# A sparse-attention layer on eight cores: hT ahead of the ties' comparison, zc's tanh and head 3's values earlier, the right output half in two banks, and a wait of GpSimd dropped

## The chip, the cores and the metric

The kernel runs as one program on all 8 cores of one Trainium2 chip. Each core computes 128 of the 1024 rows of the output; nothing is exchanged between cores, but every core needs the keys and values of all rows before its own, and all eight do the full-width work. The time is that of the device in microseconds, of the slowest core, a median over executions. The profile shows one execution, with a span for each core.

## The reference

One layer: RMS norm of x, one input projection, a gated three-tap convolution on 512 channels, sparse attention with 8 heads of 64, an output projection, RMS norm and the residual.

```python
xn = rms_norm(x, norm_pre_g[l])
proj = jnp.einsum("bsd,dp->bsp", xn, w_in[l])
h, b_gate, c_gate, z_conv, q, k, v, z_attn, q_idx, k_idx, w_idx = jnp.split(proj, split_idx, axis=-1)
y_conv = b_gate * conv3_causal(c_gate * h) * silu(z_conv)
score = sum_h w_idx * relu(q_idx . k_idx)          # over the keys of this row's chunk and before
_, sel = lax.top_k(score, 256)                     # softmax attention over these keys only
y_attn = softmax(q . k[sel] / 8) . v[sel] * silu(z_attn)
y = jnp.einsum("bsm,md->bsd", jnp.concatenate([y_conv, y_attn], axis=-1), w_out[l])
x = x + rms_norm(y, norm_post_g[l])
```

## The kernel before

Every weight comes in "units" of 128x1024 fp32 (512 KB), numbered in the order of use. A unit is used in two parts: ACT rounds it to fp32r (hi, `round_unit`, L901), GpSimd subtracts that from the raw unit (lo, `split_unit`, L509), and PE adds hi.hi, hi.lo and lo.hi (`three`, L587 to L589). Two units (26, 27) and the convolution's (12 to 19) are used whole, without a split. Units lie in a ring of places in SBUF; the queue of SP loads the next unit into a place when PE has released it.

Each engine has its own program, an order written out by hand; engines meet through semaphores alone. In time there are these stages.

1. To 118 us: keys, indexer keys and queries, the queries q, the values v. Beside it, from about 60 us, DVE and ACT find each row's 256th score: a search over bits in 32 steps, DVE counting in one half of the row and ACT in the other.
2. 118 to about 133 us: PE computes the convolution's h and c columns (`conv_unit`, L681; named W1.0 to W1.3 and W2.0 to W2.3 in the list `PE_STEPS`). Meanwhile DVE ends the search: which scores equal the bound (mE, L1251), a running count of these (the scan mC, L1254), how many are needed (need, L1256), the comparison of the ties with that (mE again, L1259), and the mask (bias, L1262, a minimum of mE and the table adm2). Then come hT (L1118, `scale_h`: h from PSUM times a row's scale, into SBUF) and u = c * hT (L1272). GpSimd ends its work on the keys (KH, KL, L530 and L532; KL is two SBUF inputs like a split) and then splits units 20 and on; before the second of these, unit 21, it waits for the mask.
3. To about 171 us, the heads. S0 to S3 are the scores of two heads each (L833, into banks 0 and 1, 2 and 3, or 5 and 6); DVE masks them and finds the maximum (m0 to m7, L1290), ACT exponentiates (e0 to e7, L1037), PE transposes (T0 to T7, L844), ACT and DVE write the transposed head in two parts (t, L1043; p, L1302), PE multiplies by the values (O0 to O7, L859, with a transpose of the gate for odd heads, L864), ACT copies a part of the result (other, L1049), and DVE sums it and, for odd heads, gates it (o, L1309 to L1318, five operations). Between the heads stand the projections za, zc and B (W3, W4, W5, units 20 to 31, all in bank 7). ACT takes tanh of za and zc (ta and tc, L1030, L1034), DVE forms ga and gz from tanh and bank 7 (L1275, L1278), then gz times B (gb, L1282); Y transposes gz (L869) and yq multiplies it with the convolution (L1326 to L1334).
4. The output projection: F0 to F5 (units 32 to 37) and G0, G1 (the last two units, left and right half), into banks 0 and 1. F0 to F3 read the convolution's part, the others the heads' part; heads 6 and 7 come last (O7). Then ACT squares each half (L1061), DVE multiplies it with the gains (oS, L1352), ACT takes the square root, DVE the reciprocal and the last product with the residual (L1359), and two queues store.

What sets the order around the change:
- S0 waits for hT (it overwrites banks 0 and 1, where h lay); W3.0 waits for u, since bank 7 and banks 4 to 7 held c; S1 waits for m0 and m1, which wait for the mask.
- W5.0 waits for gz, as both use bank 7.
- O4 waits for head 3's gated result (yTl of the step o3), since it overwrites bank 4; F0 for the first half of yq.
- m7 waits for T4, since it overwrites the buffer that T4 reads.
- GpSimd's splits are, in order, 20, 21, 22, 23, 24, 25, the convolution (L569 to L573), 28 to 39.
- The load of unit 26 waits for the mask, and what is behind it in SP's queue with it; unit 26 is used at W4.2.

Of the kernel before, what the change touches and what calls it, by code (L numbers as in the profile page):

```python
# [24 lines left out]
ALU = mybir.AluOpType  # L25
ACT = mybir.ActivationFunctionType
# [4 lines left out]
P = 128  # L31
SEQ, DM = 1024, 1024
TILES = SEQ // P
KB = DM // P
HALF = 512
CHUNK = 64
TOPK = 256
HEADS, HD = 8, 64
# [12 lines left out]
EPS = 1e-6  # L51
# [46 lines left out]
def steps(text):  # L98

    names = [(word.rstrip(".0123456789"), word) for word in text.split()]  # L100
    return [(name, *(int(n) for n in word[len(name):].split(".") if n)) for name, word in names]
# [6 lines left out]


PE_STEPS = steps("""W1.0 W1.1 W1.2 W1.3 W2.0 W2.1 W2.2 W2.3 S0 W3.0 W3.1 S1 T0 W3.2 W3.3 T1 O0 W4.0 W4.1 S2 T2 O1 W4.2 W4.3 T3 O2  # L110
W5.0 W5.1 S3 W5.2 T4 W5.3 O3 T5 Y O4 F0 F1 T6 O5 F2 T7 F3 O6 F4 O7 F5 G0 G1""")

ACT_STEPS = steps("""h21 h22 h23 h24 e0 e1 h25 t0 e2 ta e3 t1 g0 g1 o0 h28 t2 o1 e4 g2 h29 e5 tc t3 g3 o2 h30 h31 h32 h33 e6 g4 g5
t4 e7 o3 h34 t5 h35 o4 g6 h36 t6 h37 o5 g7 h38 t7 h39 o6 o7""")

DVE_STEPS = steps("""u m0 m1 m2 p0 m3 r0 r1 ga p1 o0 r2 m4 p2 r3 o1 m5 gz p3 r4 o2 r5 m6 m7 p4 gb o3 r6 yq p5 o4 p6 r7 o5 p7 o6 o7""")

POOL_UNITS = tuple(n for n in range(20, 40) if n not in PLAIN_UNITS)
CONV_AFTER = 25
# [8 lines left out]
IDX_BANKS = (2, 5, 6)  # L134
K_BANK = (3, 5, 0, 3)
CONV_BANK = {H_BLOCK: 0, C_BLOCK: 4}
LOGITS = [(h, n) for h in range(IH) for n in range(2)]


def build(nc, t_in, out):  # L140
# [16 lines left out]
    with ctx:  # L157

        xh, X, _ = place("xh", [P, KB, SEQ], F32R)
        xl, o_xl, x_end = place("xl", [P, KB, SEQ], F32R)  # L160
        xraw, _, _ = place("xraw", [P, KB, SEQ], F32, o_xl)
        KH, o_KH, _ = place("KH", [P, PAIRS, SEQ], F32R)
        KL, o_KL, _ = place("KL", [P, PAIRS, SEQ], F32R)
        rotG, _, _ = place("rotG", [P, SEQ], F32, o_KH + (PAIRS - 1) * 4 * SEQ)
        rotX, _, _ = place("rotX", [P, SEQ], F32, o_KH + (PAIRS - 2) * 4 * SEQ)
        Kf, _, _ = place("Kf", [P, PAIRS, SEQ], F32, o_KL)
# [3 lines left out]
        VP, o_V, _ = place("VP", [P, TILES, HEADS, 2, HD], F32R)  # L170
# [35 lines left out]
        def small(name, n):  # L206
            return place(name, [P, n], F32)[0]
# [11 lines left out]
        cnt, below, ge, cm, cand = (small(n, 1) for n in ("cnt", "below", "ge", "cm", "cand"))  # L219
        need, minus = small("need", 1), small("minus", 1)  # L220
        nmax, rsum, rinv = small("nmax", HEADS), small("rsum", HEADS), small("rinv", HEADS)
        sso, stdo, rstdo = small("sso", 4), small("stdo", 1), small("rstdo", 1)
        r1, r2 = small("r1", HEADS * RH), small("r2", HEADS * RH)


# [91 lines left out]

        x_first = first_a[:, X_A], first_b[:, X_B]
        rest = slice(2 * FIRST, 2 * HALF)

        def junk_of(step):

# [32 lines left out]
        def unit_lo(n):  # L355
            a = place_of(n)
            return wlo[:, a, :] if a < RING else more_lo[a - RING][:]

        def unit_hi(n):
            a = place_of(n)  # L360
            return whi[:, a, :] if a < RING else more_hi[a - RING][:]
# [135 lines left out]
        def _(pool):  # L497
# [75 lines left out]
                g.tensor_tensor(cv[:], cv[:], cv2[:], ALU.add).then_inc(done, 1)  # L573

            for n in POOL_UNITS:
                if n == POOL_UNITS[1]:
                    pool.wait_ge(S["bias_ready"], 1)
                split_unit(n)
                if n == CONV_AFTER:
                    convolve()  # L580

        @block.tensor
        def _(pe):
            mm = nc.tensor.matmul

            def three(acc, lh, ll, rh, rl_, first, last):
                mm(acc, lh, rh, start=first, stop=False)  # L587
                mm(acc, lh, rl_, start=False, stop=False)  # L588
                return mm(acc, ll, rh, start=False, stop=last)  # L589
# [208 lines left out]
            for kind, *at in PE_STEPS:  # L798
# [71 lines left out]
                    i.then_inc(S["gzT_psum"], 1)  # L870
                if kind == "G":

                    cols = slice(a * HALF, (a + 1) * HALF)
                    for k in (KB - 2, KB - 1):
                        pe.wait_ge(S["ya_lo"], k - 3)
                        pe.wait_ge(*unit_is_split(OUT_UNITS[k]))
                        hi, lo = unit_hi(OUT_UNITS[k]), unit_lo(OUT_UNITS[k])
                        i = three(pb[a], yTh[:, k, :], yTl[:, k, :], hi[:, cols], lo[:, cols], False, k == KB - 1)
                    i.then_inc(S["out_psum"], 1)
                if kind == "F":  # L880
                    n = OUT_UNITS[a]
                    if a == 0:
                        pe.wait_ge(S["s_masked"], HEADS - 1)
                    pe.wait_ge(S["yc_lo"] if a < 4 else S["ya_lo"], a // 2 + 1 if a < 4 else a - 3)
                    pe.wait_ge(*unit_is_split(n))
                    for hf in range(2):
                        cols = slice(hf * HALF, (hf + 1) * HALF)
                        i = three(pb[hf], yTh[:, a, :], yTl[:, a, :], unit_hi(n)[:, cols], unit_lo(n)[:, cols], a == 0, False)
                    i.then_inc(S["out_unit"], 1)

        @block.scalar
        def _(act):
# [163 lines left out]
            nc.scalar.preload_act_table(ACT.Sqrt)  # L1056
            act.wait_ge(S["t_lo"], 2 * HEADS)
            act.wait_ge(S["ya_lo"], PAIRS)
            for n in range(2):
                act.wait_ge(S["out_psum"], n + 1)  # L1060
                A(sqo[:, n * HALF:(n + 1) * HALF], pb[n], ACT.Square, accum_out=sso[:, n:n + 1]).then_inc(S["out_sq"], 1)  # L1061
            act.wait_ge(S["out_step"], 1)
            act.wait_ge(S["out_sq"], 2)
            A(stdo[:], sso[:, 1:2], ACT.Sqrt, bias=sso[:, 2:3], scale=1.0 / DM).then_inc(S["out_std"], 1)
            act.wait_ge(S["out_ready"], 2)
            nc.scalar.dma_start(out[:, HALF:DM], oS[:, HALF:DM]).then_inc(S["stored"], 16)

# [1 line left out]
        def _(dve):  # L1069
# [45 lines left out]
            def scale_h():  # L1115
                dve.wait_ge(S["own_psum"], H_BLOCK + 1)
                dve.wait_ge(S["r2_ready"], 1)
                V.tensor_tensor(hT[:], banks[:, 0:CB, 0:OWN], r2b[:].unsqueeze(1).to_broadcast((P, CB, OWN)), ALU.mult).then_inc(S["h_ready"], 1)  # L1118
# [135 lines left out]
            V.tensor_tensor_scan(mC[:], mE[:], zero[:].to_broadcast((P, SEQ)), RANK0, ALU.add, ALU.add).then_inc(st, 1)  # L1254
            dve.wait_ge(st, at + 2)
            V.tensor_scalar(need[:], mC[:, SEQ - 1:SEQ], below[:], 0.5, ALU.add, ALU.mult).then_inc(st, 1)  # L1256
            dve.wait_ge(st, at + 3)
            dve.wait_ge(S["over_ready"], 1)
            V.scalar_tensor_tensor(mE[:], mC[:], need[:], over[:], ALU.subtract, ALU.is_gt).then_inc(st, 1)  # L1259
# [1 line left out]
            dve.wait_ge(S["adm2_loaded"], 16)  # L1261
            V.scalar_tensor_tensor(bias[:], mE[:], -BIG, adm2[:], ALU.mult, ALU.min).then_inc(S["bias_ready"], 1)  # L1262

            scale_h()
            for kind, *at in DVE_STEPS:
                a = at[0] if at else None
                if kind == "v":
# [76 lines left out]

            dve.wait_ge(S["gP_loaded"], 16)
            dve.wait_ge(S["xr_loaded"], 16)
            for n in range(2):
                cols = slice(n * HALF, (n + 1) * HALF)
                dve.wait_ge(S["out_sq"], n + 1)
                if n == 0:  # L1350
                    V.tensor_scalar(sso[:, 2:3], sso[:, 0:1], 1.0 / DM, EPS, ALU.mult, ALU.add).then_inc(S["out_step"], 1)
                V.tensor_tensor(oS[:, cols], pb[n], gP[:, cols], ALU.mult).then_inc(S["out_scaled"], 1)  # L1352
            dve.wait_ge(S["out_std"], 1)
            V.reciprocal(rstdo[:], stdo[:]).then_inc(S["out_step"], 1)
            dve.wait_ge(S["out_step"], 2)
            dve.wait_ge(S["out_scaled"], 2)
            for n in range(2):
                cols = slice(n * HALF, (n + 1) * HALF)
                V.scalar_tensor_tensor(oS[:, cols], oS[:, cols], rstdo[:], xr[:, cols], ALU.mult, ALU.add).then_inc(S["out_ready"], 1)  # L1359
# [62 lines left out]
```

## Time and profile before

| what | value |
|---|---|
| median of 3 runs | 194.72 us (194.52 to 195.26) |
| profiled execution | 195.19 us |
| span of its slowest core (core 3) | 193.4 us |
| spans of the cores | 191.0 to 193.4 us |
| PE busy | 181.7 us, 94% |
| DVE busy | 132.9 us, 69% |
| ACT busy | 122.4 us, 63% |
| GpSimd (POOL) busy | 120.1 us, 62% |
| mean granted clock of PE | 0.991 to 0.999 |
| chain that ended last | PE 81%, DMA 5%, DVE 4%, POOL 2%, ACT 2%, issue 2% |

Shares are of the span of core 3. PE is the matmul row; its weight loads (PEld) run beside it. DVE is VectorE, ACT ScalarE, POOL GpSimd, SP SyncE. In a timeline a row gives the start, the length, the engine, the line and the operation, and in brackets how long the engine stood idle before and what released it. Rows that follow each other on one engine and are of one line are merged (x3), so their length is that of all. In the chain of waits a row is start, length and what. The ends of matmuls are modelled, and spans of POOL are rough.

### The profile page before, as it was taken

How to read it: one execution, taken by the hardware profiler on the slowest of the kernel's cores; microseconds unless marked ns; L12 is line 12 of the kernel's file. 1: busy time of each engine (PE TensorE's matmuls, PEld its weight loads, DVE VectorE, ACT ScalarE, POOL GpSimd, SP SyncE). 2: the span in 40 equal slices, each digit the busy share in tenths (PEclk: the TensorE clock that was granted, in tenths of full speed). 3: DMA queues.
4: the chain of work that ended last, by engine and by line, in shares of the span. 5: the costliest groups of instructions: out<-in, count | busy, mean ns of one | idle time of the engine just before them, and what ended most of it. 6: DMA issues, size and time to landing. Idle time of an engine off the chain costs nothing.

```text
span 193.4 us, 2796 instructions; the slowest of 8 cores (191.0 to 193.4 us)
## 1 busy us (share of the span) xinstructions
PE 181.7 (94%) x944; PEld 149.2 (77%) x944; DVE 132.9 (69%) x332; ACT 122.4 (63%) x216; POOL 120.1 (62%) x67
## 2 busy tenths in 40 slices
PE   6998999999999999999999999997999989979980
PEld 6766888888677888888888889996787667869860
DVE  0535822639968478988699999897594954795444
ACT  4457776876883665365565687752676787977450
POOL 1023100506476996976900999997999649998910
PEclk9999999999999999999999999999999999999997
DMA  6999999979726847945037179732857466494002
GB/s 170 195 309 326 337 342 286 360 194 258 215 61 220 283 107 197 265 75 214 15 65 217 50 262 335 275 123 107 307 169 251 135 219 209 134 273 147 0 0 108
DMA packets 13438, 37.78 MB, mean 195 GB/s; under 512 B 2144, under 2 KB 4320, under 8 KB 13424
## 3 DMA queue, kind: packets, MB, share of 16 engines
q1 hardware_dynamic: 13280, 37.34, 63.1%
q10 hardware_dynamic: 144, 0.26, 0.4%
q8 instruction: 7, 0.11, 0.2%
q14 instruction: 7, 0.06, 0.1%
HBM read 34.39 MB, written 0.52 MB: 181 GB/s over the span
## 4 chain that ended last, share of the span: by engine, by line
PE 81%; DMA 5%; DVE 4%; POOL 2%; ACT 2%; issue 2%; SPq 1%; DVEq 0%; ACTq 0%
PE banks L587 19%; PE banks L589 19%; PE banks L588 19%; PE banks L681 7%; DMA xraw<-xT 5%; PE banks L833 3%; PE banks L844 3%; PE banks L859 3%; POOL wlo L509 2%; PE banks L670 2%; PE banks L628 2%; PE banks L629 1%; PE banks L717 1%; PE banks L718 1%; DVE xl L1082 1%
## 5 line engine op out<-in xcount | busy, mean ns | idle before, releaser
L509 POOL TENSOR_TENSOR wlo<-wraw,whi 128x1024 fp32r<-128x1024 f32 x25 | 59.5, 2401 | 17.5 <-ACT whi L901 14.5
L901 ACT ACTIVATE whi<-wraw 128x1024 fp32r<-128x1024 f32 x23 | 23.7, 1052 | 9.5 <-DMA wraw<-units 9.5
L587 PE MATMUL banks<-whi,xh 128*128 128x512 f32 x72 | 28.2, 392 | 0.0
L589 PE MATMUL banks<-whi,xl 128*128 128x512 f32 x72 | 28.0, 389 | 0.0
L588 PE MATMUL banks<-wlo,xh 128*128 128x512 f32 x72 | 28.0, 389 | 0.0
L587 PE MATMUL banks<-xh,whi 128*128 128x512 f32 x60 | 23.7, 395 | 0.1
L588 PE MATMUL banks<-xl,whi 128*128 128x512 f32 x60 | 23.4, 390 | 0.0
L589 PE MATMUL banks<-xh,wlo 128*128 128x512 f32 x60 | 23.4, 390 | 0.0
L999 ACT ACTIVATE junk_high<-key,cand 128x512 bf16<-128x512 int16 x16 | 11.5, 721 | 10.3 <-DVE cand L1243 10.3
L999 ACT ACTIVATE junk_low<-key,cand 128x512 bf16<-128x512 f32 x16 | 11.6, 723 | 9.2 <-DVE cand L1243 7.7
L530 POOL TENSOR_SCALAR KH<-Kf 128x1024 fp32r<-128x1024 f32 x4 | 11.1, 2775 | 9.1 <-DMA Kf<-rotG 9.1
L589 PEld LDWEIGHTS banks<-whi,xl 128*128 128x128 f32 x72 | 13.5, 188 | 2.8
L588 PEld LDWEIGHTS banks<-wlo,xh 128*128 128x128 f32 x72 | 13.5, 188 | 2.8
L587 PEld LDWEIGHTS banks<-whi,xh 128*128 128x128 f32 x72 | 13.5, 188 | 2.8
L1290 DVE CUSTOM_DVE_ANT_0 Pr<-banks,bias 128x1024 f32<-128x1024 f32 x8 | 9.7, 1222 | 8.6 <-PE banks L833 7.2
L1082 DVE SCALAR_TENSOR_TENSOR xl<-xraw,first_a,xh 128x1024 fp32r<-128x1024 f32 (+1 forms) x8 | 9.6, 1220 | 5.8 <-ACT xh L913 5.8
L587 PEld LDWEIGHTS banks<-xh,whi 128*128 128x128 f32 x60 | 11.3, 188 | 2.8 <-POOL wlo L509 0.5
L589 PEld LDWEIGHTS banks<-xh,wlo 128*128 128x128 f32 x60 | 11.3, 188 | 2.4
L588 PEld LDWEIGHTS banks<-xl,whi 128*128 128x128 f32 x60 | 11.3, 188 | 2.3
L1037 ACT ACTIVATE Pr<-Pr,nmax 128x1024 f32<-128x1024 f32 x8 | 9.2, 1148 | 5.4 <-DVE nmax L1290 5.4
L1302 DVE TENSOR_TENSOR PT<-banks,PT 128x512 fp32r<-128x512 f32 x16 | 10.3, 685 | 3.2 <-ACT PT L1043 3.1
L1237 DVE TENSOR_SCALAR_CACHE_REDUCE junk_high<-key,cand 128x512 bf16<-128x512 int16 x16 | 11.9, 745 | 0.5
(224 smaller groups left out, 439.9 us busy)
## 6 DMA issues: line engine op xcount, KB each, us to landing
wraw<-units SPq DMA_DIRECT2D x30, 512.0 KB, 4.7
rows<-x_rows SPq DMA_DIRECT2D x8, 512.0 KB, 16.4
xraw<-xT SPq DMA_DIRECT2D x7, 512.0 KB, 12.5
more_raw<-units SPq DMA_DIRECT2D x5, 512.0 KB, 4.4
whi_raw<-units SPq DMA_DIRECT2D x4, 512.0 KB, 6.0
iqraw<-w_iq SPq DMA_DIRECT2D x2, 520.0 KB, 20.4
adm<-admit SPq DMA_DIRECT2D x2, 512.0 KB, 5.1
xg<-own_T SPq DMA_DIRECT2D x1, 520.0 KB, 7.0
```

Of the source, the lines that this page charges most:

```text
L509: g.tensor_tensor(unit_lo(n), unit_raw(n), unit_hi(n).bitcast(F32), ALU.subtract).then_inc(S["w_lo"], 1)
L530: g.tensor_scalar(KH[:, b, :], Kf[:, b, :], 1.0, None, ALU.mult).then_inc(S["k_hi"], 1)
L587: mm(acc, lh, rh, start=first, stop=False)
L588: mm(acc, lh, rl_, start=False, stop=False)
L589: return mm(acc, ll, rh, start=False, stop=last)
L681: i = mm(pb[CONV_BANK[b] + cb][:, 0:OWN], unit_raw(n)[:, cols], xg[:, k, :], start=(k == 0), stop=(k == KB - 1))
L901: A(unit_hi(n), unit_raw(n), ACT.Copy).then_inc(S["v_w_hi"] if n in V_UNITS else S["w_hi"], 1)
L999: A(junk_of(step)[:, HALF:SEQ], src, ACT.Sign, scale=-1.0, bias=cand[:], accum_out=below[:]).then_inc(S["below_ready"], 1)
L1082: V.scalar_tensor_tensor(xl[:, k, cols], raw, gain[:, k:k + 1], xh[:, k, cols].bitcast(F32), ALU.mult, ALU.subtract).then_inc(S["x_lo"], 1)
L1237: V.tensor_scalar(junk_of(step)[:, 0:HALF], src, cand[:], None, ALU.is_gt, ALU.add, accum_out=cnt[:]).then_inc(st, 1)
L1290: V.tensor_tensor_reduce(Pr[:, a % 3, :], banks[:, b0:b0 + 2, :].rearrange("p b s -> p (b s)"), bias[:], -SCALE, BIG, ALU.add, ALU.min, nm ...
L1302: V.tensor_tensor(PT[:, a % 2, part, 1, :], pb[2 + hf].rearrange("p (j s) -> p j s", s=P), PT[:, a % 2, part, 0, :].bitcast(F32), ALU.subt ...
```

## The change

Four edits.

1. `scale_h()` (hT) moves from behind the mask to the place between `need` and the comparison of the ties.
2. GpSimd's wait for the mask ahead of unit 21 is gone.
3. In the orders: ACT takes zc's tanh (tc) before the exponential of head 5 (e5) instead of behind it. PE does O3 right behind S3, ahead of W5.2, instead of behind W5.3; ACT's part of it (o3) moves from behind e7 to behind h33 (the rounding of unit 33), ahead of e6; DVE's part moves from behind gb to between m6 and m7.
4. The output's right half is divided: columns 512 to 767 stay in bank 1, columns 768 to 1023 go to bank 5. Each F and G then has three parts, of 512, 256 and 256 columns, and there is a G2. F0 also waits for m7 before it writes bank 5. The squares, the sums and the products with the gains come in three parts, with one more small addition on DVE (`sso[:, 4:5]`).

```diff
-W5.0 W5.1 S3 W5.2 T4 W5.3 O3 T5 Y O4 F0 F1 T6 O5 F2 T7 F3 O6 F4 O7 F5 G0 G1""")
+W5.0 W5.1 S3 O3 W5.2 T4 W5.3 T5 Y O4 F0 F1 T6 O5 F2 T7 F3 O6 F4 O7 F5 G0 G1 G2""")
-ACT_STEPS = steps("""h21 h22 h23 h24 e0 e1 h25 t0 e2 ta e3 t1 g0 g1 o0 h28 t2 o1 e4 g2 h29 e5 tc t3 g3 o2 h30 h31 h32 h33 e6 g4 g5
-t4 e7 o3 h34 t5 h35 o4 g6 h36 t6 h37 o5 g7 h38 t7 h39 o6 o7""")
+ACT_STEPS = steps("""h21 h22 h23 h24 e0 e1 h25 t0 e2 ta e3 t1 g0 g1 o0 h28 t2 o1 e4 g2 h29 tc e5 t3 g3 o2 h30 h31 h32 h33 o3 e6 g4 g5
+t4 e7 h34 t5 h35 o4 g6 h36 t6 h37 o5 g7 h38 t7 h39 o6 o7""")
-DVE_STEPS = steps("""u m0 m1 m2 p0 m3 r0 r1 ga p1 o0 r2 m4 p2 r3 o1 m5 gz p3 r4 o2 r5 m6 m7 p4 gb o3 r6 yq p5 o4 p6 r7 o5 p7 o6 o7""")
+DVE_STEPS = steps("""u m0 m1 m2 p0 m3 r0 r1 ga p1 o0 r2 m4 p2 r3 o1 m5 gz p3 r4 o2 r5 m6 o3 m7 p4 gb r6 yq p5 o4 p6 r7 o5 p7 o6 o7""")
+OUT_PARTS = ((0, slice(0, HALF)), (1, slice(HALF, HALF + 2 * P)), (5, slice(HALF + 2 * P, DM)))
             for n in POOL_UNITS:
-                if n == POOL_UNITS[1]:
-                    pool.wait_ge(S["bias_ready"], 1)
                 split_unit(n)
...
-                    for hf in range(2):
-                        cols = slice(hf * HALF, (hf + 1) * HALF)
-                        i = three(pb[hf], yTh[:, a, :], yTl[:, a, :], unit_hi(n)[:, cols], unit_lo(n)[:, cols], a == 0, False)
+                    for part, (b, cols) in enumerate(OUT_PARTS):
+                        if a == 0 and b == 5:
+                            pe.wait_ge(S["s_masked"], HEADS)
+                        i = three(out_psum(part), yTh[:, a, :], yTl[:, a, :], unit_hi(n)[:, cols], unit_lo(n)[:, cols], a == 0, False)
...
-            for n in range(2):
-                act.wait_ge(S["out_psum"], n + 1)
-                A(sqo[:, n * HALF:(n + 1) * HALF], pb[n], ACT.Square, accum_out=sso[:, n:n + 1]).then_inc(S["out_sq"], 1)
-            act.wait_ge(S["out_step"], 1)
-            act.wait_ge(S["out_sq"], 2)
-            A(stdo[:], sso[:, 1:2], ACT.Sqrt, bias=sso[:, 2:3], scale=1.0 / DM).then_inc(S["out_std"], 1)
+            for part, (_, cols) in enumerate(OUT_PARTS):
+                act.wait_ge(S["out_psum"], part + 1)
+                A(sqo[:, cols], out_psum(part), ACT.Square, accum_out=sso[:, part:part + 1]).then_inc(S["out_sq"], 1)
+            act.wait_ge(S["out_step"], 2)
+            act.wait_ge(S["out_sq"], 3)
+            A(stdo[:], sso[:, 2:3], ACT.Sqrt, bias=sso[:, 4:5], scale=1.0 / DM).then_inc(S["out_std"], 1)
...
             V.tensor_scalar(need[:], mC[:, SEQ - 1:SEQ], below[:], 0.5, ALU.add, ALU.mult).then_inc(st, 1)
+            scale_h()
             dve.wait_ge(st, at + 3)
             dve.wait_ge(S["over_ready"], 1)
             V.scalar_tensor_tensor(mE[:], mC[:], need[:], over[:], ALU.subtract, ALU.is_gt).then_inc(st, 1)
             dve.wait_ge(st, at + 4)
             dve.wait_ge(S["adm2_loaded"], 16)
             V.scalar_tensor_tensor(bias[:], mE[:], -BIG, adm2[:], ALU.mult, ALU.min).then_inc(S["bias_ready"], 1)
-            scale_h()
...
+            for part, (_, cols) in enumerate(OUT_PARTS):
+                dve.wait_ge(S["out_sq"], part + 1)
+                if part == 0:
+                    V.tensor_scalar(sso[:, 3:4], sso[:, 0:1], 1.0 / DM, EPS, ALU.mult, ALU.add).then_inc(S["out_step"], 1)
+                if part == 1:
+                    dve.wait_ge(S["out_step"], 1)
+                    V.tensor_scalar(sso[:, 4:5], sso[:, 1:2], 1.0 / DM, sso[:, 3:4], ALU.mult, ALU.add).then_inc(S["out_step"], 1)
+                V.tensor_tensor(oS[:, cols], out_psum(part), gP[:, cols], ALU.mult).then_inc(S["out_scaled"], 1)
```

## Rows read from the trace of the kernel before

**Rows 1.** List of cores: span and mean granted clock; core 6 is the slowest but one.

```profile
core 6: 192.3 us, clock 0.994
```

**Rows 2.** Timeline of core 3, 121 to 137 us: start, length, engine, line, operation [idle].

```profile
124.27 2.29 DVE L1254 TENSOR_TENSOR_SCAN mC<-mE,zero 128x1024 f16<-128x1024 bf16 x1 [0.59 <-ACT junk_low L1016]
...
124.75 3.96 POOL L532 TENSOR_TENSOR KL<-Kf,KH 128x1024 fp32r<-128x1024 f32 x1
...
126.84 2.95 DVE L1259 SCALAR_TENSOR_TENSOR mE<-mC,need,over 128x1024 bf16<-128x1024 f16 x1
...
128.67 3.34 POOL L509 TENSOR_TENSOR more_lo<-more_raw,more_hi 128x1024 fp32r<-128x1024 f32 x1
...
129.83 3.26 DVE L1262 SCALAR_TENSOR_TENSOR bias<-mE,adm 128x1024 bf16<-128x1024 bf16 x1
...
133.01 0.69 DVE L1118 TENSOR_TENSOR hT<-banks,r2b 128x520 f32<-128x520 f32 x1
...
133.80 0.50 PE L833 MATMUL banks<-KH,QTh 64*128 64x512 f32 x2 [1.31 <-issue]
```

**Rows 3.** Timeline of core 0, the same stretch; its last row from PE's alone.

```profile
123.38 2.35 POOL L509 TENSOR_TENSOR more_lo<-more_raw,more_hi 128x1024 fp32r<-128x1024 f32 x1
...
124.40 1.89 DVE L1251 TENSOR_SCALAR mE<-key,cand 128x1024 bf16<-128x1024 f32 x1
...
126.32 2.29 DVE L1254 TENSOR_TENSOR_SCAN mC<-mE,zero 128x1024 f16<-128x1024 bf16 x1
...
126.82 1.99 ACT L901 ACTIVATE whi<-wraw 128x1024 fp32r<-128x1024 f32 x2
...
128.89 1.28 DVE L1259 SCALAR_TENSOR_TENSOR mE<-mC,need,over 128x1024 bf16<-128x1024 f16 x1
...
131.52 7.12 POOL L509 TENSOR_TENSOR wlo<-wraw,whi 128x1024 fp32r<-128x1024 f32 x3 [5.79 <-DVE bias L1262]
...
133.75 0.51 PE L587 MATMUL banks<-more_hi,xo 128*128 128x512 f32 x1
```

**Rows 4.** Timeline of core 3 ahead of W5.0.

```profile
155.32 1.04 PE L844 MATMUL banks<-ident,Pr 128*128 128x128 f32 x8
...
156.69 0.69 ACT L1034 ACTIVATE tz<-banks,half_rstd 128x512 f32<-128x512 f32 x1
...
157.41 0.69 DVE L1278 SCALAR_TENSOR_TENSOR gz<-tz,banks 128x512 f32<-128x512 f32 x1 [2.02 <-ACT tz L1034]
...
158.15 0.49 PE L587 MATMUL banks<-whi,xo 128*128 128x512 f32 x1 [0.85 <-DVE gz L1278]
```

**Rows 5.** Timeline of core 3, W5.2 to F0.

```profile
159.92 7.13 POOL L509 TENSOR_TENSOR wlo<-wraw,whi 128x1024 fp32r<-128x1024 f32 x3 [2.79 <-ACT whi L901]
...
162.71 0.19 PEld L587 LDWEIGHTS banks<-whi,xo 128*128 128x128 f32 x1 [0.36 <-POOL wlo L509]
...
165.40 1.22 DVE L1290 CUSTOM_DVE_ANT_0 Pr<-banks,bias 128x1024 f32<-128x1024 f32 x1 [1.35 <-PE banks L844]
...
170.00 1.19 PE L859 MATMUL banks<-PT,VP 128*128 128x256 f32 x8 [0.79 <-DVE yTl L1318]
...
170.09 0.41 DVE L1326 TENSOR_TENSOR yTh<-banks,cv 128x256 fp32r<-128x256 f32 x1
...
171.60 0.47 PE L587 MATMUL banks<-whi,yTh 128*128 128x512 f32 x1 [0.41 <-issue]
```

**Rows 6.** Core 3: chain of waits (start, length, what), then two timeline rows.

```profile
133.80 1.66 PE banks L833 x12
...
182.59 0.95 PE banks L859 x8
...
187.41 0.23 PE banks L588
...
187.91 0.60 ACT L1061 ACTIVATE sqo<-banks 128x512 f32<-128x512 f32 x1 [0.63 <-PE banks L589]
...
188.63 0.69 DVE L1352 TENSOR_TENSOR oS<-banks,gP 128x512 f32<-128x512 f32 x1 [0.46 <-ACT sqo L1061]
```

## What I expected, before the result was known

> **What bounds the kernel now.** I read the page first (busy shares, then the chain of waits), then the list of cores, then the timelines of DVE, POOL, ACT and PE between 120 us and the end. PE is busy for 94% of the span and the chain runs mostly through it, so an edit counts only where PE stands still or where it makes PE stand still. After 118 us the slowest core, core 3, has four such places: 1.31 us ahead of S0 [rows 2], 0.85 us ahead of W5.0 [rows 4], 0.79 us ahead of O4 and 0.41 us ahead of F0 [rows 5]; behind the last matmul come another 5 us of norm and store. The profiled execution took 195.19 us for a slowest span of 193.4 us, so 1.8 us lie around the span. It was a slowish one: the median of the runs shown is 194.72. The slowest core but one had 192.3 us [rows 1].
>
> Core 3 is not like the other seven. The reader should compare the two mask operations, L1259 and L1262: on core 3 they take 2.95 and 3.26 us [rows 2]; on core 0 the first takes 1.28, and the mask is ready when GpSimd starts again, at 131.5, 2.6 us after the first one's start [rows 3]. The six others look like core 0. The reason stands between them in POOL's rows. On core 3 GpSimd is late and still subtracts when the mask is built, and the two engines take strict turns. The scan runs until 126.56; GpSimd's KL, begun at 124.75, ends only at 128.71, 2.15 us after the scan instead of 2.4 us after its own start. mE ends at 129.79, 1.08 us after KL. more_lo ends at 132.01, 2.22 us after mE. The mask ends at 133.09, 1.08 us after more_lo. On core 0 L1251 does the same: issued at 124.40 beside a split that ends at 125.73, it ends 0.56 us after it [rows 3]. So a DVE operation of this kind and a GpSimd subtraction don't overlap at all; each waits for the other's whole instruction. Operations with an operand in PSUM (hT, u, the masked scores) keep their length: hT's 0.69 at 133.01 lies beside the split that GpSimd runs on core 3 from 133.17.
>
> The Trainium skill ("SBUF — State Buffer", on the shared port pair) says that of a VectorE instruction with two SBUF inputs and a GpSimd one that reads SBUF, the first takes the pair for its whole length and the other blocks. The turns above agree (2.95 for 1.28 us). It speaks against the edit to GpSimd's wait.
>
> **GpSimd does not wait for the mask.** On seven cores GpSimd now stands still 5.79 us until the mask is ready [rows 3]. Unit 21 was rounded by ACT by about 127.9 and unit 22 by 128.8 (two in 1.99 us from 126.82), so without the wait their splits are ready while the scan runs. I play the turns forward on core 0 with the durations of rows 2:
> - scan ends 128.61; split 21 takes its turn: + 2.16 = 130.77
> - DVE runs need, then hT (0.69, PSUM, beside the split), issues mE at 129.6 and waits: 130.77 + 1.08 = 131.85
> - split 22, waiting behind mE: + 2.22 = 134.07
> - the mask, issued behind mE when split 22 already waits: + 1.08 = 135.15; before it was ready at 131.5
> - u, like hT 0.69, and a step to PE: + 0.75 = 135.90
>
> Every wait on the mask and on u is behind that: W3.0 (wants u), m0, then S1. S0 no longer waits for hT, but PE is through with it at about 133.6 and stands until 135.9, where W3.0 began at 133.75 before [rows 3]. Price: 135.90 - 133.75 = 2.15 us on core 0; on the six others the same sum from their own scan gives 2.15 too, since there as well all hangs on the scan. Bounds: nothing, or 0.1 below it, if only one split gets in between (then the mask is ready at about 133.1, u at 133.8); 2.4 if a turn costs its full 2.4. Split 21 and 22 themselves gain nothing that PE waits for. I take 2.15, because core 3 shows this very sequence.
>
> **hT ahead of the ties' comparison.** On core 3 the turns stay as they are (KL and more_lo come anyway), hT hides in the wait before mE, u ends 0.69 us earlier, at 133.8, and S0 runs in the 1.31 us that PE now stands. W3.0 comes behind S0's 1.66 us [rows 6], at 132.49 + 1.66 = 134.15 instead of 133.80 + 1.66 = 135.46: 1.3 us earlier. On the seven cores hT is hidden behind split 21 and gives nothing beside what stands above; without the splits it would give at most what PE still stands ahead of S0 there, less than core 3's 1.31. So core 3 ceases to be the slowest.
>
> **zc's tanh sooner.** W4.3 ends when T3 begins, at 155.32 [rows 4], by the profile's modelled ends up to 0.2 later. tz can start at 155.53 instead of 156.69, and gz (0.69 each) ends at 156.94. PE then comes out of O2 at 158.15 - 0.85 = 157.30 and W5.0 starts at once: 0.85 us sooner. e5 comes 0.7 later, t3 only 0.11 later, since ACT stood still before; so h30 and the split of unit 30 come at 162.30 + 0.11 = 162.4 (three splits in 7.13 from 159.92) [rows 5].
>
> **A head's values sooner.** O3 with its transpose costs PE about 1.06 us (8 matmuls in 0.95 [rows 6], one more of 0.11) and now sits behind S3. S3 ended at about 162.75 in the terms of the chain and now ends at 161.9; O3 ends at 163.0. W5.2 wants unit 30's split, for which it waited until 162.71 before [rows 5], at the cost of a restart of some 0.2. So 0.85 from the tanh and 0.2 from the vanished wait pay for O3, and T4, m7 (165.40), p4 and gb stay where they were. o3's five DVE operations, 1.4 us, move into DVE's idle 1.35 us ahead of m7. Behind gb the way is free: Y ends as before, at 170.00 - 0.79 = 169.21, and yq waits for Y only: 169.25 instead of 170.09; O4 no longer waits for yTl, F0 comes 0.84 sooner, and the order behind it keeps this. ACT's o3 sits between h33 and m6's maximum, where ACT stood idle. Splits 31 to 39 stay ahead of PE. Value 0.84; bounds 1.0 (all of O4's and F0's waits but their remainder) and -0.2 (O3 uncovered).
>
> **Right half in two banks.** F's and G's three 512-column matmuls of the right half become six of 256. Head values' matmuls have 256 columns too: 0.95/8 = 0.119 each, twice that 0.238, against 0.233 for one of 512 (0.23 to 0.24 in the chain) [rows 6]: 0.014 a triple, 8 times, 0.1 in all. At the end only 256 columns follow the last matmul: Square from 0.60 to some 0.4 (between half and all of 0.60), oS from 0.69 to 0.42 (the 256-column product [rows 5]). Old, from the last matmul's end at 187.87 (187.41 and two of 0.23): Square at 187.91, oS at 188.63, its end at 189.32 [rows 6]. New, from 187.95: Square ends about 0.2 earlier, oS starts at 188.5 and ends at 188.93, 0.39 sooner; DVE's addition for the middle part, a small operation of some 0.15 between two busy ones, may hold 0.04 of that. Gain 0.35, the matmuls' cost taken off already; bounds 0.1 (the new small operations in the way) and 0.5 (Square and oS both halved). One new wait, for the eighth mask at F0, is long met (m7 ends 166.6).
>
> **The sum.** Seven cores: 2.15 - 0.84 - 0.35 = +0.96; the slowest of them 192.3 + 0.96 = 193.3 us. Core 3: 193.4 - 1.3 - 1.2 = 190.9 us. The slowest span goes from 193.4 to 193.3, the execution from 195.19 to 195.1. An execution of before without a late core would have had 194.1, and against the median of 194.72 the forecast is 0.2 to 0.4 above. I say 195.0.
>
> **Rivals.** About 1 us (0.5%) is what a measurement can tell here.
> - *A, forecast*, 195.0, own range 194.5 to 195.7: chance 0.68.
> - *B, the splits leave the mask alone*, or only one gets between scan and mask. For it: the last three DVE operations need only short gaps. Against: core 3's two full turns, with the second split already queued. Then all cores gain 1.2: 192.3 - 1.2 + 1.8 = 192.9. Chance 0.18.
> - *C, slower: O3 in front of W5.2 pushes T4.* Place: PE behind S3. m7 waits for T4; from the point where S3's end is less than 0.85 sooner, each tenth goes into m7, p4, gb, Y, F0. For it: O3 is 1.06 long and PE has no idle time there. Against: [rows 4, 5] as worked out above. With none of it covered the 0.84 turn into -0.2: 192.3 + 2.15 + 0.2 - 0.35 + 1.8 = 196.1. Chance 0.09.
> - *D, the late core stays late* and is the slowest still (split 21 slips in before the mask and adds 2.2, hT still hidden for 0.7): 193.4 + 2.2 - 0.7 - 1.2 + 1.8 = 195.5. Against: DVE waits first. Chance 0.05, and within 0.5%.
>
> Faster than 193.75: 0.19 (B and a rest). Slower than 195.7: 0.15 (C and A's edge). Within: 0.66. The range takes in B and A: 192.8 to 195.7.
>
> **What would show it.** L1259 and L1262 at 2 to 3.3 us on all cores; POOL's 5.79 us in front of unit 21 gone; PE idle some 2 us ahead of W3.0 while S0 follows W2.3 directly; core 3 no longer the slowest; no wait for gz ahead of W5.0; O4 directly behind Y; the last oS 0.42 long. If L1259 and L1262 keep 1.3 us on the seven cores, the forecast is wrong and B holds; if PE waits ahead of T4 or DVE's m7 comes over 0.3 later relative to W4.3, it is C.

## The result, and the profile after

The changed kernel took 196.56 us (median of 8 runs, 195.72 to 200.04), the kernel before beside it 195.37 us (median of 8). The ratio is 1.0079, interval 1.0050 to 1.0108: slower by 0.8%, or 1.5 us. The forecast was 195.0 us, 0.3 above the 194.72 it stood on, with a range to 195.7; both are missed.

In some executions the cores of one die show a lower granted clock, or one core is late, and the time is over 1.5% longer; the ratios leave these out, and four comparisons on one chip, where every execution was of that kind, have times and no ratio.

The profiled execution of the comparison above took 200.04 us: its core 2, with a span of 198.1 us, stood another 3.45 us ahead of O7, at 186 us. The rows below are therefore from a second profiled execution of the same kernel, timed again on another chip: 196.95 us against 194.76, ratio 1.0111 (1.0072 to 1.0150). It is called "the changed kernel" from here on, and the other "the first profile".

The page of the changed kernel, its head and its PE rows (busy time, share and instructions; then tenths in 40 slices):

```profile
span 195.0 us, 2850 instructions; the slowest of 8 cores (191.0 to 195.0 us)
...
PE 182.4 (94%) x968; PEld 150.3 (77%) x968; DVE 135.0 (69%) x334; ACT 122.2 (63%) x218; POOL 119.2 (61%) x67
...
PEclk9999999999999999999999999999699999999997
...
core 0: 191.0 us, clock 0.992
core 1: 193.9 us, clock 0.983
...
core 4: 192.4 us, clock 0.998
...
core 6: 195.0 us, clock 0.984
```

The busy times stand where they stood before. Two things are new. The clock row has a 6 in one slice in the middle, at 136.5 to 141.4 us of this core (core 6); before, every slice but the last had full speed. And the spans fall into groups: core 0, which has its GpSimd late in this execution (as core 3 had in [rows 2]), is now the fastest, and cores 1 and 6 are slower than core 4 at a mean clock lower by 0.014 or 0.015. The mean clock also counts the time behind the last matmul, so it alone doesn't tell which cores are concerned; the windows below do.

Now the stretch of [rows 3], timeline of core 4 of the changed kernel (start, length, engine, line, operation, idle before):

```profile
125.86 2.29 DVE L1259 TENSOR_TENSOR_SCAN mC<-mE,zero 128x1024 f16<-128x1024 bf16 x1
127.49 11.84 POOL L515 TENSOR_TENSOR wlo<-wraw,whi 128x1024 fp32r<-128x1024 f32 x4 [2.22 <-ACT whi L906]
128.32 0.69 DVE L1123 TENSOR_TENSOR hT<-banks,r2b 128x520 f32<-128x520 f32 x1
128.92 2.47 DVE L1265 SCALAR_TENSOR_TENSOR mE<-mC,need,over 128x1024 bf16<-128x1024 f16 x1
131.43 3.29 DVE L1268 SCALAR_TENSOR_TENSOR bias<-mE,adm 128x1024 bf16<-128x1024 bf16 x1
131.61 0.50 PE L837 MATMUL banks<-KH,QTh 64*128 64x512 f32 x2
134.64 0.69 DVE L1277 TENSOR_TENSOR u<-banks,hT 128x520 f32<-128x520 f32 x1
135.38 0.50 PE L591 MATMUL banks<-more_hi,xo 128*128 128x512 f32 x1 [2.11 <-DVE u L1277]
```

GpSimd's 5.79 us of idle time are gone. The ties' comparison takes 2.47 us, the mask 3.29 instead of 1.23, and the mask is ready 6.57 us behind the scan's end (134.72 - 128.15). hT's 0.69 us costs nothing, as DVE would have waited there. PE is through with S0 in time and then stands 2.11 us for u. On core 0 of the first profile, the core for which the forecast had played the turns forward, W3.0 began at 135.74; the forecast was 135.90.

So far this is the forecast. What it doesn't hold is in the next rows: windows of core 1 of the changed kernel, whose W3.0 begins at 135.54 behind 2.24 us of idle time (columns: window and its length, busy us and instructions of PE, PEld, DVE, ACT, POOL; granted clock of PE; DMA share, GB/s).

```profile
128.00:134.00 6.00, 5.31 (x46) 4.58 (x44) 5.93 (x5) 2.57 (x3) 6.00 (x3) 1.00 0.47 158
134.00:136.00 2.00, 0.46 (x2) 0.41 (x3) 2.00 (x3) 0.00 (x0) 2.00 (x1) 1.00 0.24 72
136.00:138.00 2.00, 2.00 (x7) 1.57 (x6) 1.77 (x4) 1.34 (x3) 2.00 (x2) 0.55 0.67 240
138.00:140.00 2.00, 2.00 (x6) 1.34 (x5) 0.00 (x0) 2.00 (x3) 1.46 (x1) 0.60 0.27 72
140.00:142.00 2.00, 2.00 (x16) 1.37 (x16) 0.21 (x1) 0.00 (x0) 1.93 (x1) 1.00 0.77 281
```

And the same windows of core 4, where it didn't happen:

```profile
136.00:138.00 2.00, 2.00 (x10) 1.64 (x9) 1.61 (x4) 1.50 (x3) 2.00 (x2) 1.00 0.61 231
138.00:140.00 2.00, 2.00 (x15) 1.13 (x14) 0.00 (x0) 1.84 (x3) 1.41 (x2) 1.00 0.78 254
```

Both cores stood some 2 us. Then core 1 was granted about half the clock (1.2 GHz instead of 2.4) for 3.4 us of these 4 (0.45 and 0.40 of 2 us each are missing, 1.7 us of full clock) and did 13 matmuls where core 4 did 25. From W3.0's start to the end of the last matmul core 4 took 51.66 us (135.38 to 187.04), core 1 53.22 (135.54 to 188.76), core 6 53.20 (136.67 to 189.87). A fall of the clock costs 1.55 us, and as the time is that of the slowest core, one fallen core is enough. In the two profiles of this kernel 15 cores stood 2.1 to 2.7 us ahead of W3.0 (the sixteenth is the late core), and 8 of them fell, four in each profile. It isn't the longest idle times that fell: one core fell behind 2.10 us, another kept its clock behind 2.35. The fall began between 0.4 us ahead of W3.0's start and 1.1 us behind it, so a first matmul at full speed doesn't show that the clock has held. The lists of cores of the executions behind the ratios say the same of those that have no profile: all 11 of this kernel (seven and four) have a core with a mean clock of 0.985 or less, and of the 27 of the kernel before beside the second profile one has.

### The profile page after: what moved, and what is told of

The parts are those of the page before. It is cut to its first block, busy times and chain, and to the rows that moved or that the text cites. A ratio compares the mean times of both kernels' runs of the same rounds, so it can differ in the third digit from the quotient of the medians.

```text
span 198.1 us, 2850 instructions; the slowest of 8 cores (192.5 to 198.1 us)
## 1 busy us (share of the span) xinstructions
PE 183.1 (92%) x968; PEld 150.9 (76%) x968; DVE 134.8 (68%) x334; ACT 122.6 (62%) x218; POOL 119.3 (60%) x67
## 4 chain that ended last, share of the span: by engine, by line
PE 29%; DVE 21%; DMA 13%; SPq 12%; ACT 12%; issue 8%; POOL 2%; DVEq 1%; ACTq 0%
DMA rows<-x_rows 8%; PE banks L591 6%; DMA wraw<-units 5%; PE banks L592 5%; PE banks L593 5%; ACT junk_high L1004 5%; SPq L417 4%; PE banks L863 4%; PE banks L848 3%; ACT junk_low L1004 3%; DVE ge L1246 3%; DVE VP L1128 3%; DVE cand L1248 3%; PE banks L837 2%; POOL wlo L515 2%
## 5 line engine op out<-in xcount | busy, mean ns | idle before, releaser
L515 POOL TENSOR_TENSOR wlo<-wraw,whi 128x1024 fp32r<-128x1024 f32 x25 | 61.8, 2488 | 22.5 <-ACT whi L906 21.3
L863 PE MATMUL banks<-PT,VP 128*128 128x256 f32 x64 | 10.4, 309 | 3.5 <-DVE yf L1316 3.5
```

The lines of the kernel that those rows point to most:

```text
L515: g.tensor_tensor(unit_lo(n), unit_raw(n), unit_hi(n).bitcast(F32), ALU.subtract).then_inc(S["w_lo"], 1)
L863: i = mm(pb[4][:, 0:2 * P], VP[:, j, a, :, :].rearrange("p s d -> p (s d)"), PT[:, a % 2, j, :, :].rearrange("p s r -> p (s r)"), start=(j ...
```

## The experiments

The theory to be tested: (T) the loss is that of the turns between DVE and GpSimd, about 2.15 us, and of PE's clock, which falls behind the new idle time, about 1.5 us. The rivals: (R1) turns alone, and the rest is a stage further behind (O3 ahead of W5.2, or the 256-column matmuls); (R2) an edit other than GpSimd's wait loses. The expectations call T theory L, and its part on the clock K; they name rivals of their own, O, G, N and P. The first four runs (`wait_back`, `one_split`, `only_wait_gone`, `pe_filled`) are those without a ratio. They were repeated on another chip, where all ratios below were measured; each comparison has the kernel before beside it.

**The wait put back** into the changed kernel.

```diff
             for n in POOL_UNITS:
+                if n == POOL_UNITS[1]:
+                    pool.wait_ge(S["bias_ready"], 1)
                 split_unit(n)
```

> The changed kernel with GpSimd's wait for the mask (ahead of unit 21) put back; the three other edits stay. Theory L (the engines' turns on the shared SBUF port, plus the fall of PE's clock that follows the idle time, are all of the loss): L1259 and L1262 about 1.28 and 1.23 us on every core whose GpSimd is in time, no idle of PE over 0.6 us ahead of W3.0, clock at 0.99 or more on all cores; time 1.2 us below the kernel before, about 0.6% (0.994). Rival O (the new order or the third bank cost something too): the time is at or above that of before (1.00 to 1.003).

> The changed kernel with GpSimd's wait for the mask put back, once more, beside the changed kernel itself. Theory L (turns on the shared port and the fall of the clock behind the idle time are all of the loss): W3.0 where before has it, within 0.2 us, no idle above 0.6 us ahead of it, clock 1.00 in the ten microseconds from there; from W3.0 to the last matmul 51.6 us instead of 52.5; time 0.994 of before. Rival O (order or banks cost too): 1.00 or above.

The first: 204.27 us beside 205.01, no ratio. The repeat: 193.46 us beside 194.76, ratio 0.9923 (0.9895 to 0.9951), faster than both kernels. Its core 4, timeline:

```profile
129.04 1.28 DVE L1267 SCALAR_TENSOR_TENSOR mE<-mC,need,over 128x1024 bf16<-128x1024 f16 x1
130.35 1.23 DVE L1270 SCALAR_TENSOR_TENSOR bias<-mE,adm 128x1024 bf16<-128x1024 bf16 x1
131.66 9.51 POOL L515 TENSOR_TENSOR wlo<-wraw,whi 128x1024 fp32r<-128x1024 f32 x4 [6.26 <-DVE bias L1270]
133.27 0.50 PE L593 MATMUL banks<-more_hi,xo 128*128 128x512 f32 x1
```

Both mask operations have their own length again (1.28, 1.23), PE doesn't stand ahead of W3.0, which comes 2.11 us sooner than on core 4 of the changed kernel. From W3.0 to the last matmul it takes 51.63 us, like core 4 of the changed kernel (51.66): behind W3.0 the two kernels are the same where the clock holds. So R2 and rival O fall: the dropped wait is all of the loss, 1.88% or 3.7 us, and the other three edits gain. One thing came otherwise than expected: in the profiled execution core 1 has a mean clock of 0.987 and the longest span, 193.2 us. It had stood 2.42 us at 16.7 us, when PE waited for its input xl, and its clock was at 0.50 for 3.4 us behind that: the same fall behind an idle time that has nothing to do with the change.

**One split let through**, the wait ahead of the next unit instead.

```diff
             for n in POOL_UNITS:
+                if n == POOL_UNITS[2]:
+                    pool.wait_ge(S["bias_ready"], 1)
                 split_unit(n)
```

> The changed kernel with the wait for the mask one unit later, ahead of unit 22 instead of unit 21 (or none). Theory L: exactly one split takes a turn, between the scan and L1259. L1259 then reads about 2.3 us (it waits from 129.6 to 130.8 and runs 1.08), the mask behind it 1.23; the mask is ready at 133.1 on a core like core 0 and u at 133.85, so W3.0 begins within 0.3 us of where it began before and the clock stays. Time as wait_back's within 0.3 us, 0.6% below before. Rival G (what costs is that GpSimd works at all beside the mask, in proportion): half of the loss, W3.0 1.1 us later, time about 1.00.

> The changed kernel with the wait ahead of unit 22, once more. Theory L: one turn of 2.2 us, L1259 2.47 us, L1262 1.23; mask ready at 133.0 on a core like core 0 (scan's end plus 4.5), u 0.75 later, W3.0 at 133.8 to 133.9, at most 0.3 us later than before and with an idle of PE of 0.2 to 0.5 us; clock 1.00; time as wait_back's to within 0.3 us. Rival G: W3.0 1 us later and time 1.00.

The first: 203.67 us beside 205.01, no ratio. The repeat: 193.61 us, ratio 0.9944 (0.9916 to 0.9972). Timeline of its core 4:

```profile
127.60 2.81 POOL L515 TENSOR_TENSOR wlo<-wraw,whi 128x1024 fp32r<-128x1024 f32 x1 [2.22 <-ACT whi L908]
129.03 2.47 DVE L1267 SCALAR_TENSOR_TENSOR mE<-mC,need,over 128x1024 bf16<-128x1024 f16 x1
131.53 1.23 DVE L1270 SCALAR_TENSOR_TENSOR bias<-mE,adm 128x1024 bf16<-128x1024 bf16 x1
133.41 0.50 PE L593 MATMUL banks<-more_hi,xo 128*128 128x512 f32 x1
```

The split begins while the scan runs and makes the comparison wait (2.47 us); the mask has nothing against it and takes 1.23. It is ready at 132.76 instead of 131.58, but since u comes right behind it, W3.0 begins at 133.41, 0.14 us later than with no split between. One turn is free, the second costs, and rival G (a loss in proportion, W3.0 1.1 us later) falls.

**PE filled**: the changed kernel, with eight small matmuls ahead of S0. They go into a bank that S0 overwrites, so the output is the same, and the idle time ahead of W3.0 becomes work.

```diff
                         pe.wait_ge(S["h_ready"], 1)
+                    if a == 0:
+                        for _ in range(8):
+                            mm(pb[0][:, 0:P], ident[:], ident[:], start=True, stop=True)
                     pe.wait_ge(S["k_lo"], a + 1)
```

> The changed kernel with nine more matmuls of PE (identity by identity, fp32, 128 columns, into bank 0, which S0 then overwrites) ahead of S0, about 2.0 us, so that PE does not stand idle while it waits for u; nothing of the output depends on them. Theory K (the part of the loss beyond the 2.15 us of turns is the fall of the granted clock after that idle time): mask, u and W3.0 come as in the changed kernel (2.4 us later than before), yet the clock stays at 0.99 or above on all cores; time 1.3 to 1.7 us below the changed kernel, that is 0.8 to 1.2 us above or at before (1.000 to 1.005). Rival N (the clock falls by itself or the loss lies later): time as the changed kernel's, 1.008, with clocks of 0.983 again on some cores.

> The changed kernel with eight matmuls of identity by identity ahead of S0 (1.8 us, into bank 0, which S0 overwrites), once more. Theory K: W3.0 as late as in the changed kernel (2.3 us later than before), no idle of PE above 0.6 us ahead of it, clock 1.00 from there on all cores, and the slowest cores end 1.6 us sooner than in the changed kernel; time 1.000 to 1.004 of before. Rival N (the clock falls without the idle time): clocks near 0.983 on half of the cores and 1.007 or more.

The first, with nine of these matmuls: 205.78 us beside 205.01, no ratio. The repeat: 195.62 us, ratio 1.0046 (1.0017 to 1.0074), 1.3 us faster than the changed kernel beside it, by adding work to the busiest engine. Timeline of its core 3, then two windows of it:

```profile
129.68 2.47 DVE L1268 SCALAR_TENSOR_TENSOR mE<-mC,need,over 128x1024 bf16<-128x1024 f16 x1
132.11 1.95 PE L829 MATMUL banks<-ident 128*128 128x128 f32 x16
132.19 3.27 DVE L1271 SCALAR_TENSOR_TENSOR bias<-mE,adm 128x1024 bf16<-128x1024 bf16 x1
136.12 0.50 PE L591 MATMUL banks<-more_hi,xo 128*128 128x512 f32 x1 [0.47 <-DVE u L1280]
```

```profile
136.00:138.00 2.00, 1.88 (x8) 1.57 (x9) 2.00 (x4) 0.76 (x1) 2.00 (x2) 1.00 0.60 188
138.00:140.00 2.00, 2.00 (x14) 1.38 (x14) 0.35 (x2) 2.00 (x5) 2.00 (x1) 1.00 0.61 205
```

(The eight matmuls stand in the trace as 16 records, x16.) The turns are those of the changed kernel (2.47, 3.27), but PE stands only 0.47 us (0.67 at most on any core) and the clock is 1.00 behind W3.0 on all eight cores; from W3.0 to the last matmul core 3 takes 51.64 us. This run alone has the turns without the fall, and so splits the loss: 1.0046 - 0.9923 is 1.23% or 2.4 us for the turns, 1.0111 - 1.0046 is 0.65% or 1.3 us for the clock. By the intervals the second difference is good to about 0.9 us only; that there is one is also shown by the lists of cores, where none of the 11 executions behind this ratio has a core below 0.990, and its size by the 1.55 us of the traces. Rival N falls, and R1 too, as there is nothing left for a later stage.

**The changed kernel again**, unaltered, in the same comparison.

> The changed kernel unaltered, on the same chip as the three others, so that they can be compared with it. Theory L with K: 1.005 to 1.011 of before; mask 3.6 us later than before, W3.0 2.3 us later, idle ahead of it 2.1 to 2.7 us, and on some of the cores a granted clock of 0.5 for 3 to 4 us behind it. A rival that puts the loss into the disturbance of one chip says 0.994 to 1.0 here.

196.95 us, ratio 1.0111 (1.0072 to 1.0150); its rows stand above.

**Edit 2 alone**: the kernel before without GpSimd's wait.

```diff
-                if n == POOL_UNITS[1]:
-                    pool.wait_ge(S["bias_ready"], 1)
```

> The kernel before with nothing changed but GpSimd's wait for the mask taken out. Theory L: both turns, mask at 135.15 on a core like core 0, then hT to 135.8, S0 behind it, W3.0 at 137.5, 3.7 us later than before; PE idle 3.7 us ahead of S0; the clock falls after it on most cores, for another 1.6 us. Time 3.7 to 5.5 us above before: 1.019 to 1.028. Rival P (GpSimd's earlier start pays somewhere later and only hT's move spoils it): at or below before.

> The kernel before with GpSimd's wait for the mask taken out and nothing else changed, beside the three other edits alone. Theory L with K: mask 6.5 us behind the scan's end (before: 2.8), hT and S0 behind it, W3.0 at scan's end plus 8.8 (before 5.15), 3.7 us later; an idle of PE of about 3.8 us ahead of S0; the clock at 0.5 behind it on at least half of the cores, worth 1.6 us; time 1.019 to 1.028. Rival P (the wait's loss comes only with hT's new place): within 1.00 to 1.005.

The first: 204.56 us beside 205.01, no ratio. The repeat: 200.78 us beside 195.40, ratio 1.0264 (1.0236 to 1.0293). Its core 6, timeline and a window:

```profile
129.31 2.96 DVE L1257 SCALAR_TENSOR_TENSOR mE<-mC,need,over 128x1024 bf16<-128x1024 f16 x1
132.31 3.26 DVE L1260 SCALAR_TENSOR_TENSOR bias<-mE,adm 128x1024 bf16<-128x1024 bf16 x1
136.28 0.79 PE L831 MATMUL banks<-KH,QTh 64*128 64x512 f32 x2 [3.74 <-issue]
```

```profile
136.00:138.00 2.00, 1.73 (x8) 1.56 (x10) 0.87 (x2) 0.00 (x0) 2.00 (x2) 0.50 0.71 205
```

Here hT sits behind the mask, so the turns hold S0 itself: PE stands 3.7 to 3.9 us on seven cores, and on all seven the clock falls, to 0.50 (1.2 GHz). On core 6 it is there when S0 begins, and from S0 to W3.0 it takes 2.85 us (136.28 to 139.13) instead of 1.59 (core 4 of before, 132.18 to 133.77). On core 2 the clock stayed at 0.50 for 6.8 us, twice as long as on the others. The eighth core, with the late GpSimd, stood 1.34 us and kept its clock. Rival P falls: the removed wait costs without hT's new place too, and more. The removal costs 5.2 us here and 3.7 with edit 1 beside it, which hides hT and leaves PE idle for less.

**The other three edits, each alone** in the kernel before: hT; the three orders; the output's right half in two banks.

```diff
@@ hT
             V.tensor_scalar(need[:], mC[:, SEQ - 1:SEQ], below[:], 0.5, ALU.add, ALU.mult).then_inc(st, 1)
+            scale_h()
...
-            scale_h()
@@ orders: PE's, and ACT's and DVE's as in the change
-W5.0 W5.1 S3 W5.2 T4 W5.3 O3 T5 Y O4
+W5.0 W5.1 S3 O3 W5.2 T4 W5.3 T5 Y O4
@@ banks: edit 4 as in the change
+OUT_PARTS = ((0, slice(0, HALF)), (1, slice(HALF, HALF + 2 * P)), (5, slice(HALF + 2 * P, DM)))
```

> The kernel before with hT alone moved ahead of the ties' comparison. By the prediction: nothing to 0.6 us on a core whose GpSimd is in time (the idle time ahead of S0 there), 1.3 us on a late one. So the time is 0 to 0.6 us lower, 0.997 to 1.000, unclear from no change. Rival: the mask, now 0.65 us later than before relative to the scan, holds m0 and S1 and costs: 1.002.

> The kernel before with the three orders alone changed: zc's tanh ahead of e5, O3 behind S3, o3 ahead of m7. By the prediction 0.84 us less, 0.9957: from W3.0 to W5.0 0.85 less, none lost or won from W5.0 to F0, T5 waits for p4 and F0 for yq. Rival C of the prediction (O3 pushes T4): F0 no sooner than before relative to W3.0, time 1.000 to 1.002.

> The kernel before with the output's right half in two banks and nothing else changed. By the prediction 0.35 us less from the last matmul but one on, of which 0.08 is paid by the shorter matmuls: 0.9982. The traces of the changed kernel already say more: 5.2 us instead of 5.8 from the last matmul to the end, so 0.6 us less, 0.997. Rival (256-column matmuls cost PE more than 0.24 a pair): F0 to the last matmul longer by over 0.2 us and the time unchanged.

| kernel | us | ratio | interval |
|---|---|---|---|
| before | 195.40 | | |
| hT alone | 195.18 | 0.9991 | 0.9974 to 1.0008 |
| orders alone | 194.80 | 0.9959 | 0.9940 to 0.9978 |
| banks alone | 195.72 | 0.9993 | 0.9973 to 1.0012 |

The ratios are not the quotients of the medians shown; for the banks the two even point different ways, so little does this comparison say of them. hT gives nothing that can be measured alone: on the cores in time PE stood 0.57 us at most ahead of S0. The orders gain 0.8 us, so rival C's price isn't paid. The banks' gain is too small for the comparison, but its place shows it. Core 4 of the kernel with the banks alone, timeline of the tail:

```profile
186.81 0.38 ACT L1068 ACTIVATE sqo<-banks 128x256 f32<-128x256 f32 x1 [0.23 <-PE banks L595]
187.09 0.74 DVE L1361 TENSOR_TENSOR oS<-banks,gP 128x256 f32<-128x256 f32 x2
187.75 0.15 DVE L1363 RECIPROCAL rstdo<-stdo 128x1 f32<-128x1 f32 x1
```

and the same of the kernel before, core 4:

```profile
186.28 0.60 ACT L1061 ACTIVATE sqo<-banks 128x512 f32<-128x512 f32 x1 [0.63 <-PE banks L589]
187.00 0.69 DVE L1352 TENSOR_TENSOR oS<-banks,gP 128x512 f32<-128x512 f32 x1 [0.47 <-ACT sqo L1061]
187.60 0.15 DVE L1354 RECIPROCAL rstdo<-stdo 128x1 f32<-128x1 f32 x1
```

From the last Square's start to the reciprocal it is 0.94 us instead of 1.32, 0.38 less, where this run's expectation had 0.6.

## Why the prediction was wrong

**The step that failed** is the price of the dropped wait, and in it one term: PE's new idle time ahead of W3.0 was counted at its length, 2.15 us, and nothing was put on what an idle PE does to its own clock. The length was right (2.1 to 2.7 us on the cores that had it). The fall behind it costs another 1.55 us on about half of the cores (8 of 15), and each execution behind the ratios has at least one core that shows it. Without that term the changed kernel is in the forecast's own range, near its end: with PE filled it took 195.62 us, forecast 194.5 to 195.7. The profile of before could have priced it. In this stretch its PE stood 1.31 us at most [rows 2], at full clock, and the forecast went well past that. And behind the last matmul, where PE has nothing more to do, each core shows how soon the clock falls. Windows of core 0 of the kernel before:

```profile
186.00:187.00 1.00, 0.18 (x1) 0.00 (x0) 0.53 (x2) 0.69 (x3) 0.00 (x0) 1.00 0.00 0
187.00:188.00 1.00, 0.00 (x0) 0.00 (x0) 0.95 (x3) 0.29 (x1) 0.00 (x0) 1.00 0.00 0
188.00:189.00 1.00, 0.00 (x0) 0.00 (x0) 1.00 (x2) 0.00 (x0) 0.00 (x0) 0.72 0.00 0
189.00:190.00 1.00, 0.00 (x0) 0.00 (x0) 0.16 (x1) 0.00 (x0) 0.00 (x0) 0.50 0.63 236
```

PE's work ends at 186.18, and the clock is at 0.50 from about 188.44 (0.56 of the window's last us at half makes 0.72): 2.3 us behind it. On core 3 it was 3.2 us (187.87 to about 191.06, its window from 191 to 192 us has 0.53), on core 2, the last of the eight, 5.0. These rows were there and weren't read. Beside core 0's 2.3 us a wait of 2.15 us, and of up to 2.7 on some of seven cores, was at risk of a fall to half the clock; a rival for it belonged into the forecast, and by the 1.55 us that the runs then showed the range had to reach to about 195.0 + 1.6 = 196.6.

The Trainium skill ("TensorE: Matmul & The Clock Gate", Part 1) says that the throttled clock is the default state and that activity releases it, with 1.2 and 2.4 GHz as the two levels. The trace agrees: on core 6 of the kernel without the wait the clock is 0.50 in the whole of the window behind the 3.74 us and 1.00 in the one ahead of them. By this an idle PE puts its clock at risk, and the prediction didn't weigh it.

**The turns** came as played. Predicted: mask ready 6.54 us behind the scan's end on core 0 (135.15 - 128.61), measured 6.56 there (135.07 - 128.51) and 6.57 on core 4. W3.0: 135.90 predicted, 135.74 measured. Rival B fell. Its price holds where its condition was made: with one split between, W3.0 comes 0.14 us later, and the kernel takes 0.9944 of before.

**hT and the late core.** Core 3 of the profile of before was to cease being the slowest. In the changed kernel the core with the late GpSimd (core 0) has no idle time ahead of W3.0, which begins at 134.17, and is the fastest, 191.0 us; 190.9 was predicted for such a core. Rival D fell.

**tanh and values sooner.** Predicted -0.84. Timeline of core 4 of the changed kernel, answering [rows 4, 5]:

```profile
155.53 0.69 ACT L1039 ACTIVATE tz<-banks,half_rstd 128x512 f32<-128x512 f32 x1 [0.84 <-PE banks L674]
...
157.16 0.40 PE L591 MATMUL banks<-whi,xo 128*128 128x512 f32 x1
...
161.59 1.22 PE L863 MATMUL banks<-PT,VP 128*128 128x256 f32 x8
...
165.33 1.23 DVE L1295 CUSTOM_DVE_ANT_0 Pr<-banks,bias 128x1024 f32<-128x1024 f32 x1 [0.61 <-PE banks L848]
...
167.31 1.17 PE L848 MATMUL banks<-ident,Pr 128*128 128x128 f32 x8 [0.73 <-DVE PT L1307]
168.89 1.19 PE L863 MATMUL banks<-PT,VP 128*128 128x256 f32 x8
...
170.69 0.47 PE L591 MATMUL banks<-whi,yTh 128*128 128x512 f32 x1 [0.61 <-issue]
```

The wait for gz ahead of W5.0 is gone: W3.0 to W5.0 is 21.78 us instead of 22.78 (core 4 of before: 133.77 to 156.55), 1.0 less where 0.85 was said. O4 stands directly behind Y. But from W5.0 to F0 it is 13.53 us instead of 13.45, since T5 now waits 0.73 us for head 4's second part (p4) and F0 0.61. Net -0.92, with a wait for p4 that the prediction didn't name; O3's 1.22 us between S3 and W5.2 is paid for, and rival C fell. The orders alone gave 0.80 us less.

**Banks.** Predicted -0.35; the tail from the last Square gives 0.38, the matmuls take 0.1 back (F0 to the last matmul's end 16.35 us instead of 16.24), which leaves about 0.3, and the time of the whole shows -0.14 with an interval from -0.5 to +0.2 us.

**The sum, core by core.** +0.96 was said for the seven. Core 4 took a span of 192.1 us before and takes 192.4. Its scan ended 0.49 us sooner in this execution (128.15 instead of 128.64), for a reason outside the change; from the scan's end it lost 0.8: 2.10 us more to W3.0 (7.23 instead of 5.13), 0.92 less from there to F0, 0.11 more to the last matmul's end, 0.5 less behind it. The slowest, core 6, has 195.0, of which 1.55 is the clock: 193.4 without it, and 193.3 was predicted for the slowest. That the two agree so closely is in part luck, since W3.0 begins anywhere from 134.8 to 136.8 us on the seven cores of this execution. The step from the cores to the median was wrong as well: the forecast put only 0.3 us on the median, since it counted the late core's loss out of it, but with PE filled, where the clock holds, the kernel takes 0.9 us more than before (0.3 to 1.4). That is the seven cores' +0.96; the gain on the late core isn't seen in the medians.

**Open.** Why one core falls behind 2.10 us and another doesn't behind 2.35 isn't settled: what PE had done just before was the same in the program. Shorter idle times aren't safe either. Between 1.35 and 2.1 us the traces of all runs hold ten in the midst of PE's work. The clock fell to 0.50 behind two of them, both in the first `only_wait_gone`: 1.72 us on core 5 (PE waits for xl, until 11.36) and 1.81 us on core 1 (ahead of S0). Behind the eight others, of 1.37 to 1.88 us, it didn't.

## What to carry to other kernels

A stall of the matmul engine has two prices, its length and what it does to the clock behind it; look up the longest idle time that the profile of before shows at full clock and how soon the clock falls behind the last matmul, and leave the range open for whatever goes past that. Two engines that take turns can be let through once for nothing if something else is late anyway; count the turns, and place the wait at the first that costs, instead of dropping it. Where a core must wait, a few matmuls nobody needs can be worth their time, but removing the wait is worth more (here 1.3 against 3.7 us).

## What the runs showed of the hardware

- **PE's clock behind an idle time**, core executions in these runs: up to 1.6 us, no fall; 1.7 to 1.9 us, 2 of 4; 2.1 to 2.7 us ahead of W3.0, 8 of 15; 3.7 to 3.9 us ahead of S0, 7 of 7. The granted clock is then 0.50 (1.2 GHz) for 3.4 us, on one core for 6.8, and behind W3.0 PE ends 1.55 us later. Behind the last matmul the clock falls after 1.9 to 5.2 us (80 cores, in ten profiles: those of all kernels with a ratio and the first profile).
- **DVE and GpSimd**: with both operands in SBUF on DVE's side, an operation and a subtraction of GpSimd did not overlap in any row read here. 1.28 and 1.23 us become 2.47 to 2.96 and 3.26 to 3.29, whatever of the two began first. An operation with an operand in PSUM keeps its 0.69 us beside them. A comparison of one array in SBUF with a scalar (mE, L1251) waited for a subtraction as well, 1.89 us on core 0 of before, but took 0.75 on core 3 in the midst of KH (L530), an operation of GpSimd with one array: not everything that GpSimd does holds DVE up.
